# Ten places instead of six for the rows of an indirect gather, from its 257th row set on

## The chip, the cores and the metric

One core of a Trainium2 chip runs the whole program. The metric is the device time of one execution in microseconds (us), the median of several runs.

## The reference, cut to what matters

The layer is an encoder block: three token mixers, then PEER, a retrieval of single-neuron experts, and a final norm. The change acts in PEER. All is float32, for 512 tokens of 1024 numbers.

```python
# token mixers (HGRN2 scan, short convolution, attention to 256 memory tokens)
x = x + token_mixers(rms_norm(x), mem, ...)          # merged @ w_out
# PEER: 8 heads, 128 x 128 product keys, 16 experts for each head and token
h = rms_norm(x)
q = (h @ w_q).reshape(T, 8, 2, 128)
s = einsum('thpd,hpkd->thpk', q, sub_keys)
top_s, top_i = top_k(s, 16)
cand = top_s[:, :, 0, :, None] + top_s[:, :, 1, None, :]
best_s, best_pos = top_k(cand, 16)                    # -> expert_idx
gate = softmax(best_s)
ub, vb = u[expert_idx], v[expert_idx]                 # tables of 16384 x 1024
act = gelu(einsum('td,thkd->thk', h, ub))
x = x + einsum('thk,thkd->td', gate * act, vb)
return rms_norm(x)
```

## The kernel before

The 512 tokens are four tiles of 128, and each tile has 128 slots (8 heads x 16 experts), so there are 512 slots in all. For one slot GpSimd issues an indirect DMA that brings 128 rows of 8 KB (u and v of the expert side by side, 1 MB) to one of six places in SBUF; VectorE takes the dot products with u, ScalarE the gelu and a diagonal matrix of weights, and TensorE multiplies that with v and adds it up in PSUM. A place is taken again when TensorE has counted `used` for its slot. The mixers work on two halves of 256 tokens. The program is one list of steps (`plan`), which every engine follows in order; slots (`gather` steps) are laid between the steps of the second half's mixers, between the queries, keys and top-k of tiles 2 and 3 (slots 256 to 380 or so), and the last 130 or so come with no other work between them. The index list of a group of 16 slots has to be ready (`idx_done`) before its gathers are issued.

Of the kernel before, what the change touches and what calls it, by code (L numbers as in the profile page):

```python
# [17 lines left out]
ALU = mybir.AluOpType  # L18
ACT = mybir.ActivationFunctionType
AX_X = mybir.AxisListType.X  # L20

P = 128
T = 512
D = 1024
# [4 lines left out]
HALVES = T // HALF  # L29
NMEM = 256  # L30
H = 4
CH = 64
NCH = T // CH
BW = 512
# [6 lines left out]
TOP = 16  # L41
SLOTS = PH * TOP
RING = 6
QH = 8
HQ = PH // QH

# [19 lines left out]
BRANCH_ORDER = (1, 2, 0)  # L66
# [205 lines left out]
def build(nc, a, out):  # L272
# [19 lines left out]
    with ExitStack() as ctx:  # L292
        def sb(name, shape, dt=F32):
            return ctx.enter_context(nc.sbuf_tensor(name, shape, dt))

        def sem(name):
            return ctx.enter_context(nc.semaphore(name))
# [9 lines left out]
        g_fin = sb("g_fin", [P, D])  # L307
        hT = sb("hT", [P, KD, T])
        W = sb("W", [P, WSLOTS, KD * WCOLS])
        mkT = sb("mkT", [P, H, NMEM])  # L310
        mv = sb("mv", [P, NMEM // P, BW])
        oT = sb("oT", [P, H, T])

        ys = sb("ys", [P, 4096])
# [12 lines left out]
        tmp = sb("tmp", [P, 2, HALF])  # L327
        qpT = sb("qpT", [P, 2, HALF])
        tiny = sb("tiny", [P, 32])
        acts = sb("acts", [P, 3, RING])  # L330
        diag = sb("diag", [P, RING, P])

        junk = qpT[:, :, :].rearrange("p c t -> p (c t)").bitcast(BF16)

# [61 lines left out]
        x_nat, opened = sem("x_nat"), sem("opened")  # L396
        ssq_done, h2_done = sem("ssq_done"), sem("h2_done")
        gd_done, ge_done, idx_done, gate_done = sem("gd_done"), sem("ge_done"), sem("idx_done"), sem("gate_done")
        landed = [sem(f"landed{i}") for i in range(RING)]
        dot, gel, wgt, dia, used = sem("dot"), sem("gel"), sem("wgt"), sem("dia"), sem("used")  # L400
        drained, fsq, fdone, out_done = sem("drained"), sem("fsq"), sem("fdone"), sem("out_done")
        top1_done, lb_diff = sem("top1_done"), sem("lb_diff")
# [8 lines left out]
        def n_of(r, key):  # L411
            return place[r][key] + 1
# [15 lines left out]
        outn = out.rearrange("b (t p) n -> (b t) p n", p=P)  # L428


        def land_count(g):
            return 16 * (g // RING + 1)

        block = ctx.enter_context(nc.Block())

# [40 lines left out]
        @block.gpsimd  # L476
        def _(pool):
            for t in range(NT):
                for k in range(SLOTS):
                    g = t * SLOTS + k  # L480
                    if k % (SLOTS // QH) == 0:
                        pool.wait_ge(idx_done, QH * t + k // (SLOTS // QH) + 1)
                    pool.wait_ge(used, g + 1)
                    pool.indirect_dma_start(ring[:, g % RING, :], None, a["uv"],  # L484
                                            bass.IndirectOffsetOnAxis(ap=idx[:, t, k:k + 1], axis=0))\
                        .then_inc(landed[g % RING], 16)


        @block.tensor
        def _(pe):  # L490
# [19 lines left out]
            def products(t, k):  # L510

                g = t * SLOTS + k
                s = g % RING
                pe.wait_ge(dia, g + 1)
                for c in range(2):
                    last = mm(wide[:, 512 * c:512 * c + 512], diag[:, s, :], ring[:, s, D + 512 * c:D + 512 * c + 512],  # L516
                              start=False, stop=False, skip_group_check=True)
                last.then_inc(used, 1)

            for step in tensor_order(steps):  # L520
# [125 lines left out]
                elif kind == "turn_p":  # L646
                    _, f, h = step
                    u = H * f + h
                    if u >= 1:
                        pe.wait_ge(y2_done, u)  # L650
                    else:
                        pe.wait_ge(o_kept, H)
                    pe.wait_ge(pnorm, u + 1)
                    for m in range(2):
                        for t in range(TPH):
                            last = nc.tensor.transpose(tp[:, m * HALF + t * P:m * HALF + t * P + P],
                                                       prob[:, t, m * P:m * P + P], ident)
                    last.then_inc(p_turned, 1)
                elif kind == "values":
                    _, f, h = step  # L660
                    u = H * f + h
                    pe.wait_ge(pT_done, u + 1)
                    for m in range(2):
                        last = mm(tp[:, 0:HALF], mv[:, m, h * P:h * P + P], probT[:, m, :], start=(m == 0), stop=(m == 1))
                    last.then_inc(pv_made, 1)
                elif kind == "wout":
                    _, f, b, t = step
                    w = need_weights(step, 0)
                    pe.wait_ge(B_free, n_of("B", ("branch", f, BRANCH_ORDER[-1], 3, 1, "br")))
                    r, key = pieces[0]  # L670
                    bank = open_piece(r, key)
                    project(r, key, bank[:, 0:WCOLS], lambda k: merged[:, k, t * P:t * P + P], lambda k: w[:, k, :])
                elif kind == "turn":
                    _, f, t = step
                    for g, (r, key) in enumerate(pieces):
                        bank = open_piece(r, key)
                        pe.wait_ge(h2_done, TPH * f + t + 1)
                        for k in range(4):
                            last = nc.tensor.transpose(bank[:, k * P:k * P + P],
                                                       h2[:, TPH * f + t, (4 * g + k) * P:(4 * g + k + 1) * P], ident)  # L680
                        last.then_inc(A_full, 1)
                elif kind == "query":
                    _, f, b, c = step
                    w = need_weights(step, 0)
                    pe.wait_ge(A_free, n_of("A", ("turn", f, TPH - 1, 1)))
                    r, key = pieces[0]
                    bank = open_piece(r, key)
                    project(r, key, bank[:, 0:HALF], lambda k: w[:, k, c * P:c * P + P], lambda k: merged[:, k, :])
                elif kind == "keys":
                    _, f, b = step  # L690
                    pe.wait_ge(late_in, 48)
                    for c, (r, key) in enumerate(pieces):
                        hp = 2 * b + c
                        bank = open_piece(r, key)
                        pe.wait_ge(A_free, n_of("A", ("query", f, b, c)))
                        for t in range(TPH):
                            last = mm(bank[:, t * P:t * P + P], qpT[:, c, t * P:t * P + P], keys[:, hp * NK:hp * NK + NK],
                                      start=True, stop=True)
                        last.then_inc(A_full, 1)
                elif kind == "open":  # L700
                    t = step[1]
                    if t == 0:
                        pe.wait_ge(st_done, 2 * H)
                        pe.sem_inc(used, RING)
                    else:
                        pe.wait_ge(drained, t)
                    pe.wait_ge(B_free, n_of("B", ("wout", t // TPH, 3, TPH - 1)))
                    for c in range(2):
                        last = mm(wide[:, 512 * c:512 * c + 512], ident, x2[:, t % TPH, 512 * c:512 * c + 512],
                                  start=True, stop=False, skip_group_check=True)  # L710
                    last.then_inc(opened, 1)
                elif kind == "gather":
                    _, t, k, n = step
                    for i in range(n):
                        products(t, k + i)
# [3 lines left out]
        def _(act):  # L719
# [13 lines left out]
            def spread_gate(g):  # L733

                t, k = divmod(g, SLOTS)
                act.wait_ge(gate_done, QH * t + k // (SLOTS // QH) + 1)
                act.wait_ge(used, g + 1)
                af(diag[:, g % RING, :], ident, ACT.Copy, scale=gate[:, t, k:k + 1]).then_inc(wgt, 1)  # L738

            def weigh(g):  # L740

                s = g % RING
                act.wait_ge(dot, g + 1)
                af(acts[:, 1, s:s + 1], acts[:, 0, s:s + 1], ACT.Gelu).then_inc(gel, 1)  # L744
                act.wait_ge(wgt, g + 1)
                act.wait_ge(gel, g + 1)
                af(diag[:, s, :], diag[:, s, :], ACT.Copy, scale=acts[:, 1, s:s + 1]).then_inc(dia, 1)  # L747
# [187 lines left out]
        def _(dve):  # L935
            done = [0]
            ve = nc.vector
# [17 lines left out]
            def dots(t, k, n):  # L955
                for i in range(n):
                    g = t * SLOTS + k + i
                    s = g % RING
                    dve.wait_ge(landed[s], land_count(g))

                    ve.tensor_tensor_reduce(ring[:, s, 0:D], ring[:, s, 0:D], h2[:, t, :], 1.0, 0.0, ALU.mult, ALU.add,  # L961
                                            acts[:, 0, s:s + 1]).then_inc(dot, 1)

            for step in steps:
# [236 lines left out]
                    dots(t, k, n)  # L1201
                elif kind == "drain":
                    t = step[1]
                    dve.wait_ge(used, RING + (t + 1) * SLOTS)
                    dve.wait_ge(dot, (t + 1) * SLOTS)
                    ve.tensor_copy(h2[:, t, :], wide[:, :]).then_inc(drained, 1)
                elif kind == "last":
# [41 lines left out]
```

## Time and profile before

| | before |
| --- | --- |
| median of 3 runs | 2061.41 us (2057.93 to 2064.15) |
| the profiled execution's time | 2069.17 us |
| its span | 2067.4 us |
| PE busy | 1799.0 us (87%) |
| VectorE busy | 1102.8 us (53%) |
| ScalarE busy | 815.9 us (39%) |
| GpSimd busy | 552.3 us (27%) |
| queue of the gather | 536.90 MB, 65.4% of 16 engines' span |
| queue of the weights | 104.39 MB, 13.4% |
| a gather from issue to landing | 9.6 us (median of 512) |
| mean granted TensorE clock | 0.958 |

A share of busy time is a mean over stages that have different limits, so a stretch is read by itself. The chain of waits that ended last is 54% PE, 21% DMA and 14% VectorE.

### The profile page before, as it was taken

How to read it: one execution, taken by the hardware profiler on the slowest of the kernel's cores; microseconds unless marked ns; L12 is line 12 of the kernel's file. 1: busy time of each engine (PE TensorE's matmuls, PEld its weight loads, DVE VectorE, ACT ScalarE, POOL GpSimd, SP SyncE). 2: the span in 40 equal slices, each digit the busy share in tenths (PEclk: the TensorE clock that was granted, in tenths of full speed). 3: DMA queues.
4: the chain of work that ended last, by engine and by line, in shares of the span. 5: the costliest groups of instructions: out<-in, count | busy, mean ns of one | idle time of the engine just before them, and what ended most of it. 6: DMA issues, size and time to landing. Idle time of an engine off the chain costs nothing.

```text
span 2067.4 us, 18957 instructions
## 1 busy us (share of the span) xinstructions
PE 1799.0 (87%) x5776; PEld 1066.6 (52%) x5776; DVE 1102.8 (53%) x2941; ACT 815.9 (39%) x2080; POOL 552.3 (27%) x516
## 2 busy tenths in 40 slices
PE   7999898998888889888999999879987768787786
PEld 5458787887544444344567666535552323222222
DVE  3004534113776888845533443566778887554444
ACT  2113225102443444455555553444444544433333
POOL 0000000001243334323333223333333334333332
PEclk9999999999999999999999999999999889999999
DMA  5322222354999999988999999999999999999997
GB/s 228 109 68 95 72 76 88 126 189 158 393 366 357 382 394 397 389 338 315 369 355 366 353 367 411 351 381 373 376 362 355 354 364 387 420 421 422 421 421 302
DMA packets 92949, 644.60 MB, mean 312 GB/s; under 512 B 10288, under 2 KB 11440, under 8 KB 16944
## 3 DMA queue, kind: packets, MB, share of 16 engines
q0 software_dynamic: 73728, 536.90, 65.4%
q1 hardware_dynamic: 18544, 104.39, 13.4%
q10 hardware_dynamic: 576, 2.10, 0.3%
q8 instruction: 46, 0.75, 0.1%
q14 instruction: 55, 0.45, 0.1%
HBM read 641.26 MB, written 2.10 MB: 311 GB/s over the span
## 4 chain that ended last, share of the span: by engine, by line
PE 54%; DMA 21%; DVE 14%; ACT 6%; issue 4%; POOL 1%; ACTq 0%; DVEq 0%; SPq 0%; POOLq 0%
PE bank L507 29%; PE wide L516 21%; DMA arena<-in_uv,arena 21%; DVE arena L961 4%; DVE arena L1147 2%; DVE arena L1144 2%; DVE arena L1166 1%; ACT diag L747 1%; PE wide L615 1%; DVE ys L1151 1%; POOL arena L484 1%; ACT acts L744 1%; PE bank L529 1%; PE bank L631 1%; ACT arena L817 0%
## 5 line engine op out<-in xcount | busy, mean ns | idle before, releaser
L516 PE MATMUL wide<-arena,diag 128*128 128x512 f32 x2048 | 999.7, 632 | 213.8 <-ACT diag L747 213.7
L484 POOL DMA_INDIRECT arena<-in_uv,arena x512 | 552.1, 1078 | 1492.5 <-PE wide L516 949.5
L961 DVE CUSTOM_DVE_ANT_0 arena<-arena 128x1024 f32<-128x1024 f32 x512 | 614.8, 1223 | 353.8 <-DMA arena<-in_uv,arena 352.6
L516 PEld LDWEIGHTS wide<-arena,diag 128*128 128x128 f32 x2048 | 392.2, 200 | 758.9 <-ACT diag L747 383.9
L507 PE MATMUL bank<-hT,W 128*128 128x256 f32 (+2 forms) x1600 | 408.2, 411 | 6.9 <-ACT ys L838 4.5
L507 PEld LDWEIGHTS bank<-hT,W 128*128 128x128 f32 x1600 | 309.4, 194 | 110.3 <-issue 74.0
L744 ACT ACTIVATE acts<-acts 128x1 f32<-128x1 f32 x512 | 102.7, 200 | 617.3 <-DVE acts L961 616.7
L747 ACT ACTIVATE diag<-diag,acts 128x128 f32<-128x128 f32 x512 | 205.6, 401 | 48.7 <-ACT acts L744 1.9
L738 ACT ACTIVATE diag<-cst,arena 128x128 f32<-128x128 f32 x512 | 198.2, 387 | 0.1
L507 PE MATMUL bank<-mx,W 128*128 128x256 f32 x512 | 115.2, 379 | 0.7 <-ACT mx L897 0.7
L507 PEld LDWEIGHTS bank<-mx,W 128*128 128x128 f32 x512 | 97.1, 190 | 25.6 <-issue 13.8
L1105 DVE TENSOR_TENSOR gsb<-gsb,bank 128x256 f32<-128x256 f32 x32 | 13.5, 421 | 152.6 <-PE bank L507 152.6
L507 PE MATMUL bank<-ys,W 128*128 128x256 f32 x384 | 90.7, 379 | 0.0
L744 ACT ACT_TABLE_LOAD x68 | 87.2, 1283 | 1.2
L507 PEld LDWEIGHTS bank<-ys,W 128*128 128x128 f32 x384 | 73.0, 190 | 9.9
L876 ACT ACTIVATE gsb<-bank 128x256 f32<-128x256 f32 x48 | 18.3, 383 | 141.6 <-PE bank L507 141.5
L1010 DVE TENSOR_TENSOR_SCAN arena<-arena 128x512 f32<-128x512 f32 x4 | 4.9, 1225 | 129.6 <-ACT arena L799 116.0
L507 PE MATMUL bank<-W,mx 128*128 128x256 f32 x256 | 56.8, 379 | 1.1 <-issue 1.1
L507 PEld LDWEIGHTS bank<-W,mx 128*128 128x128 f32 x256 | 48.6, 190 | 11.4 <-issue 5.3
L904 ACT ACTIVATE qpT<-bank 128x256 f32<-128x256 f32 x32 | 12.2, 381 | 93.0 <-PE bank L507 93.0
L961 DVE DVE_READ_ACCUMULATOR2_ANT acts<- 128x1 f32 x512 | 42.5, 83 | 0.0
L916 ACT ACT_TABLE_LOAD x32 | 41.1, 1283 | 0.6
(154 smaller groups left out, 1060.3 us busy)
## 6 DMA issues: line engine op xcount, KB each, us to landing
W<-in_w_in SPq DMA_DIRECT2D x52, 1024.0 KB, 5.0
W<-in_w_pq SPq DMA_DIRECT2D x16, 1024.0 KB, 6.9
W<-in_w_br SPq DMA_DIRECT2D x24, 512.0 KB, 5.8
W<-in_w_out SPq DMA_DIRECT2D x8, 1024.0 KB, 7.8
arena<-in_uv,arena POOLq DMA_INDIRECT x512, 9.6
W<-in_w_kv SPq DMA_DIRECT2D x4, 1024.0 KB, 13.3
hT<-in_xT SPq DMA_DIRECT2D x4, 512.0 KB, 9.4
arena<-in_x SPq DMA_DIRECT2D x4, 512.0 KB, 6.2
```

The costliest lines, as they stand in the source:

```text
L484: pool.indirect_dma_start(ring[:, g % RING, :], None, a["uv"], bass.IndirectOffsetOnAxis(ap=idx[:, t, k:k + 1], axis=0))\
L507: last = mm(outp, lhs(k), rhs(k), start=(k == 0), stop=(k == kc - 1))
L516: last = mm(wide[:, 512 * c:512 * c + 512], diag[:, s, :], ring[:, s, D + 512 * c:D + 512 * c + 512], start=False, stop=False, skip_group_ ...
L529: last = mm(bank[:, 0:n], ones, sq[:, k, :], start=(k == 0), stop=(k == KD - 1))
L615: last = mm(wide[:, n * P:n * P + P], kdn[d][:, n // 2, n % 2, :], v[:, n // 2, h * P:h * P + P], start=True, stop=True)
L738: af(diag[:, g % RING, :], ident, ACT.Copy, scale=gate[:, t, k:k + 1]).then_inc(wgt, 1)
L744: af(acts[:, 1, s:s + 1], acts[:, 0, s:s + 1], ACT.Gelu).then_inc(gel, 1)
L747: af(diag[:, s, :], diag[:, s, :], ACT.Copy, scale=acts[:, 1, s:s + 1]).then_inc(dia, 1)
L916: af(bq, bq, ACT.Exp).then_inc(ge_done, 1)
L961: ve.tensor_tensor_reduce(ring[:, s, 0:D], ring[:, s, 0:D], h2[:, t, :], 1.0, 0.0, ALU.mult, ALU.add, acts[:, 0, s:s + 1]).then_inc(dot, 1)
L1144: tick(ve.max(value[:, i, o_:o_ + 8], source(i)))
L1147: tick(ve.max_index(where[:, i, o_:o_ + 8], value[:, i, o_:o_ + 8], source(i)))
```

## The change

The gather's ring has six places for slots 0 to 255 and ten from slot 256 on. The four further places are two halves of `hT` (the normed input), `oT` (the output of the scan) and the memory of `mkT` and `mv`, which are now one tensor. `diag` and `acts`, which each have an entry for a place, grow from six to ten. The first four gathers of the wide ring wait for the last matmuls that read the old contents; later ones wait for the slot that was last in their place. `used` starts from 1 in place of 6, and the waits are renumbered to match. The memory set aside for the descriptors of dynamic DMA is set to 8192.

```diff
@@ -41,6 +41,9 @@
 TOP = 16
 SLOTS = PH * TOP
 RING = 6
+WIDER = 10
+WIDE_FROM = 256
+SECOND = (6, 7, 8, 9, 4, 5, 0, 1, 2, 3)
 QH = 8
 HQ = PH // QH
 
@@ -307,8 +310,9 @@
         g_fin = sb("g_fin", [P, D])
         hT = sb("hT", [P, KD, T])
         W = sb("W", [P, WSLOTS, KD * WCOLS])
-        mkT = sb("mkT", [P, H, NMEM])
-        mv = sb("mv", [P, NMEM // P, BW])
+        mem_kv = sb("mem_kv", [P, 2 * D])
+        mkT = mem_kv[:, 0:H * NMEM].rearrange("p (h m) -> p h m", h=H)
+        mv = mem_kv[:, D:2 * D].rearrange("p (m e) -> p m e", m=NMEM // P)
         oT = sb("oT", [P, H, T])
 
         ys = sb("ys", [P, 4096])
@@ -327,8 +331,8 @@
         tmp = sb("tmp", [P, 2, HALF])
         qpT = sb("qpT", [P, 2, HALF])
         tiny = sb("tiny", [P, 32])
-        acts = sb("acts", [P, 3, RING])
-        diag = sb("diag", [P, RING, P])
+        acts = sb("acts", [P, 3, WIDER])
+        diag = sb("diag", [P, WIDER, P])
 
         junk = qpT[:, :, :].rearrange("p c t -> p (c t)").bitcast(BF16)
 
@@ -396,7 +400,7 @@
         x_nat, opened = sem("x_nat"), sem("opened")
         ssq_done, h2_done = sem("ssq_done"), sem("h2_done")
         gd_done, ge_done, idx_done, gate_done = sem("gd_done"), sem("ge_done"), sem("idx_done"), sem("gate_done")
-        landed = [sem(f"landed{i}") for i in range(RING)]
+        landed = [sem(f"landed{i}") for i in range(WIDER)]
         dot, gel, wgt, dia, used = sem("dot"), sem("gel"), sem("wgt"), sem("dia"), sem("used")
         drained, fsq, fdone, out_done = sem("drained"), sem("fsq"), sem("fdone"), sem("out_done")
         top1_done, lb_diff = sem("top1_done"), sem("lb_diff")
@@ -428,8 +432,30 @@
         outn = out.rearrange("b (t p) n -> (b t) p n", p=P)
 
 
+        rows_at = [ring[:, i, :] for i in range(RING)]
+        rows_at += [hT[:, 4 * i:4 * i + 4, :].rearrange("p k t -> p (k t)") for i in range(2)]
+        rows_at += [oT[:, :, :].rearrange("p h t -> p (h t)"), mem_kv[:, :]]
+
+        def spot(g):
+            return g % RING if g < WIDE_FROM else SECOND[(g - WIDE_FROM) % WIDER]
+
         def land_count(g):
-            return 16 * (g // RING + 1)
+            return 16 * sum(spot(i) == spot(g) for i in range(g + 1))
+
+        def wait_free(engine, g):
+
+            if g < RING:
+                engine.wait_ge(used, 1)
+            elif g < WIDE_FROM:
+                engine.wait_ge(used, 1 + g - RING + 1)
+            elif g < WIDE_FROM + WIDER - RING:
+                engine.wait_ge(A_full, n_of("A", ("branch", 1, BRANCH_ORDER[-1], 3, 1, "gate")))
+                engine.wait_ge(y0_done, H * HALVES)
+                engine.wait_ge(pv_made, H * HALVES)
+            elif g < WIDE_FROM + WIDER:
+                engine.wait_ge(used, 1 + g - (WIDER - RING) - RING + 1)
+            else:
+                engine.wait_ge(used, 1 + g - WIDER + 1)
 
         block = ctx.enter_context(nc.Block())
 
@@ -480,10 +506,10 @@
                     g = t * SLOTS + k
                     if k % (SLOTS // QH) == 0:
                         pool.wait_ge(idx_done, QH * t + k // (SLOTS // QH) + 1)
-                    pool.wait_ge(used, g + 1)
-                    pool.indirect_dma_start(ring[:, g % RING, :], None, a["uv"],
+                    wait_free(pool, g)
+                    pool.indirect_dma_start(rows_at[spot(g)], None, a["uv"],
                                             bass.IndirectOffsetOnAxis(ap=idx[:, t, k:k + 1], axis=0))\
-                        .then_inc(landed[g % RING], 16)
+                        .then_inc(landed[spot(g)], 16)
 
 
         @block.tensor
@@ -510,10 +536,10 @@
             def products(t, k):
 
                 g = t * SLOTS + k
-                s = g % RING
+                s = spot(g)
                 pe.wait_ge(dia, g + 1)
                 for c in range(2):
-                    last = mm(wide[:, 512 * c:512 * c + 512], diag[:, s, :], ring[:, s, D + 512 * c:D + 512 * c + 512],
+                    last = mm(wide[:, 512 * c:512 * c + 512], diag[:, s, :], rows_at[s][:, D + 512 * c:D + 512 * c + 512],
                               start=False, stop=False, skip_group_check=True)
                 last.then_inc(used, 1)
 
@@ -701,7 +727,7 @@
                     t = step[1]
                     if t == 0:
                         pe.wait_ge(st_done, 2 * H)
-                        pe.sem_inc(used, RING)
+                        pe.sem_inc(used, 1)
                     else:
                         pe.wait_ge(drained, t)
                     pe.wait_ge(B_free, n_of("B", ("wout", t // TPH, 3, TPH - 1)))
@@ -734,12 +760,12 @@
 
                 t, k = divmod(g, SLOTS)
                 act.wait_ge(gate_done, QH * t + k // (SLOTS // QH) + 1)
-                act.wait_ge(used, g + 1)
-                af(diag[:, g % RING, :], ident, ACT.Copy, scale=gate[:, t, k:k + 1]).then_inc(wgt, 1)
+                wait_free(act, g)
+                af(diag[:, spot(g), :], ident, ACT.Copy, scale=gate[:, t, k:k + 1]).then_inc(wgt, 1)
 
             def weigh(g):
 
-                s = g % RING
+                s = spot(g)
                 act.wait_ge(dot, g + 1)
                 af(acts[:, 1, s:s + 1], acts[:, 0, s:s + 1], ACT.Gelu).then_inc(gel, 1)
                 act.wait_ge(wgt, g + 1)
@@ -955,10 +981,10 @@
             def dots(t, k, n):
                 for i in range(n):
                     g = t * SLOTS + k + i
-                    s = g % RING
+                    s = spot(g)
                     dve.wait_ge(landed[s], land_count(g))
 
-                    ve.tensor_tensor_reduce(ring[:, s, 0:D], ring[:, s, 0:D], h2[:, t, :], 1.0, 0.0, ALU.mult, ALU.add,
+                    ve.tensor_tensor_reduce(rows_at[s][:, 0:D], rows_at[s][:, 0:D], h2[:, t, :], 1.0, 0.0, ALU.mult, ALU.add,
                                             acts[:, 0, s:s + 1]).then_inc(dot, 1)
 
             for step in steps:
@@ -1201,7 +1227,7 @@
                     dots(t, k, n)
                 elif kind == "drain":
                     t = step[1]
-                    dve.wait_ge(used, RING + (t + 1) * SLOTS)
+                    dve.wait_ge(used, 1 + (t + 1) * SLOTS)
                     dve.wait_ge(dot, (t + 1) * SLOTS)
                     ve.tensor_copy(h2[:, t, :], wide[:, :]).then_inc(drained, 1)
                 elif kind == "last":
@@ -1240,7 +1266,7 @@
         "uv": _np.concatenate([g["peer_u"][0], g["peer_v"][0]], axis=1),
     }
     arrays = {k: _np.ascontiguousarray(v_) for k, v_ in arrays.items()}
-    nc = _bacc.Bacc("TRN2", target_bir_lowering=False, num_devices=1)
+    nc = _bacc.Bacc("TRN2", target_bir_lowering=False, num_devices=1, dynamic_dma_scratch_size=8192)
     args = {k: nc.dram_tensor(f"in_{k}", v_.shape, F32, kind="ExternalInput").ap() for k, v_ in arrays.items()}
     out = nc.dram_tensor("out_y", (1, T, D), F32, kind="ExternalOutput").ap()
     build(nc, args, out)
```

## Rows read from the trace of the kernel before

**Rows 1.** Busy time by stretch: us, busy by engine, clock, DMA share, GB/s.

```profile
core 0: us, PE busy (x) PEld busy (x) DVE busy (x) ACT busy (x) POOL busy (x), PEclk, DMA share, GB/s
...
1420.00:1460.00 40.00, 36.12 (x110) 20.74 (x111) 31.26 (x90) 20.44 (x57) 13.32 (x13) 0.96 1.01 411
1460.00:1500.00 40.00, 38.24 (x126) 22.30 (x125) 28.11 (x88) 17.78 (x54) 16.54 (x16) 1.00 0.94 361
...
1660.00:1720.00 60.00, 42.49 (x82) 17.05 (x83) 52.82 (x187) 27.49 (x74) 23.38 (x20) 0.89 0.92 361
...
1760.00:2050.00 290.00, 228.34 (x462) 78.93 (x461) 143.09 (x233) 107.16 (x350) 107.65 (x113) 0.99 1.01 421
```

**Rows 2.** Waits from 1345 to 1720 us: total, times, longest.

```profile
POOL arena L484 <- PE wide L516: 226.2, 114, 9.9
...
DVE arena L961 <- DMA arena<-in_uv,arena: 64.8, 44, 3.6
```

**Rows 3.** The chain that ended last, from 1340 us: start, us, what.

```profile
1431.82 8.10 DMA arena<-in_uv,arena
...
```

## The prediction
> The gathers set the pace here. Once nothing else is left to do, the DMA engines are full and move 421 GB/s, and 113 slots take 290 us, about 2.5 us each of 1 MB [rows 1]. There, four more places can bring nothing. The change can pay only from slot 256, near 1345 us, to about 1720 us, where the slots lie between queries, keys and top-k. In that stretch the DMA share is mostly 0.92 to 0.94 and the rate near 361 GB/s, with one stretch at 411 [rows 1].
>
> GpSimd waits there 226.2 us of 375 for TensorE to free a place, once for 9.9 us, and VectorE then waits 64.8 us for landings [rows 2]. The chain that ended last goes through a whole landing of 8.10 us after a burst of other work [rows 3]: six places are full after 15 us of transfer, so a long top-k or a run of projections stops the queue. Ten places let it run 25 us ahead.
>
> The sum: 375 us at about 365 GB/s are 137 MB. At 411 to 421 GB/s they would take 326 to 334 us, so 41 to 49 us is the ceiling; VectorE's 64.8 us of waiting would allow it. VectorE is busy 52.82 of 60 us near the end of the stretch [rows 1] and the index lists come just ahead of their slots, so I expect about half, 23 us. Against it stands no added work on any engine, and the new waits for the mixers are met long before slot 256. The last 130 slots keep their 2.5 us each.
>
> The strongest way to the other side is that the halved descriptor memory holds fewer gathers in flight, so that GpSimd issues late from slot 0 on and the share falls by a further 1% over the 1450 us of gathers: the kernel would then take about 2075 us if the wider ring gave nothing.
>
> I predict 2038 us, with 2022 to 2058 as the range. The chances are 0.80 for faster by over 0.3%, 0.12 for within 0.3%, and 0.08 for slower by over 0.3%.

## The result and the profile after

The changed kernel took 2032.26 us (median of 4 runs, 2025.23 to 2033.97) against 2062.78 us before (2057.93 to 2065.55, 4 runs beside it). The ratio is 0.9839, with a 95% interval of 0.9817 to 0.986, so the kernel is 1.4 to 1.8% faster, by about 30.5 us. The profiled execution has a span of 2030.5 us; before it was 2067.4.

Busy time of VectorE is 1099.1 us after and 1102.8 before, and the gather's queue moved the same 536.90 MB. No work was taken away: what went is waiting. The busy time by stretch of the kernel after shows it, cut at times that answer to those of [rows 1]:

```profile
core 0: us, PE busy (x) PEld busy (x) DVE busy (x) ACT busy (x) POOL busy (x), PEclk, DMA share, GB/s
...
1420.00:1460.00 40.00, 38.40 (x127) 22.61 (x126) 29.04 (x88) 18.83 (x60) 17.87 (x14) 1.00 1.01 420
1460.00:1500.00 40.00, 36.82 (x113) 20.45 (x112) 33.29 (x118) 18.49 (x52) 17.84 (x16) 1.00 1.01 420
...
1620.00:1660.00 40.00, 27.15 (x57) 11.19 (x56) 37.88 (x132) 20.85 (x52) 14.99 (x14) 0.91 0.94 386
...
1740.00:2010.00 270.00, 213.42 (x434) 73.36 (x432) 132.00 (x214) 95.93 (x321) 100.38 (x104) 1.00 1.01 421
```

From 1420 to 1500 us the DMA engines are now as full as they are at the end, at 420 GB/s (411 and 361 before). In the top-k of tile 3 they still are not: 0.94 and 386 GB/s, with VectorE busy 37.88 of 40 us. The last stretch moves 421 GB/s in either kernel.

The whole stretch that the change acts on, before and then after:

```profile
1345.00:1720.00 375.00, 302.97 (x788) 151.21 (x787) 291.31 (x973) 164.91 (x456) 137.51 (x126) 0.92 0.93 366
```

```profile
1340.00:1690.00 350.00, 292.29 (x788) 148.66 (x787) 288.82 (x973) 164.52 (x456) 148.42 (x130) 0.94 0.98 402
```

The waits of the kernel after from 1340 to 1690 us (total, times, longest) answer to [rows 2]. First those of all engines, then VectorE's own:

```profile
POOL arena L510 <- PE wide L542: 88.9, 64, 7.9
...
POOL hT L510 <- PE wide L542: 44.9, 13, 5.5
...
POOL oT L510 <- PE wide L542: 29.9, 11, 5.6
...
POOL mem_kv L510 <- PE wide L542: 7.6, 12, 0.8
```

```profile
DVE arena L1170 <- ACT ys L936: 29.5, 6, 5.7
DVE arena L987 <- DMA arena<-in_uv,arena: 9.2, 9, 1.3
...
DVE mem_kv L987 <- DMA mem_kv<-in_uv,arena: 1.2, 1, 1.2
```

VectorE's waits for landings fell from 64.8 to 10.4 us. A new one took part of their place: 29.5 us in which top-k waits for its scores, which ScalarE copies out of PSUM behind TensorE's queries and keys. GpSimd's waits for a place fell from 226.2 to 171.3 us; they are harmless while the DMA engines are full, as from 1420 to 1500 us. In the top-k of tile 3 (1560 to 1720 us before, 1540 to 1690 us after) VectorE waited for landings as follows before, and not at all after:

```profile
DVE arena L961 <- DMA arena<-in_uv,arena: 11.4, 8, 2.9
```

In the chain of the kernel before, a landing of 8.10 us stood in the period from 1431.82 us [rows 3]. One period of the chain after (start, us, what) has none; it runs through TensorE, a top-k and a dot product behind it, and back:

```profile
1440.29 3.70 PE wide L542 x8
1443.99 3.45 PE bank L533 x16
1447.44 3.43 PE wide L542 x8
1450.87 3.45 PE bank L533 x16
1454.33 3.43 PE wide L542 x8
1457.76 0.91 PE bank L723 x8
1458.69 0.39 ACT ys L936
1459.10 0.50 DVE arena L1170 x2
...
1465.20 1.12 DVE arena L987
1466.66 0.41 ACT diag L773
1467.11 3.70 PE wide L542 x8
```

The period is 1467.11 - 1440.29 = 26.8 us for ten slots. Before, three such periods, from one start of a top-k to the third after it, are 85.2 us, or 28.4 us for ten slots:

```profile
1412.79 0.48 DVE L1144 MAX8 arena<-ys 128x8 f32<-128x128 f32 x2
...
1497.95 0.48 DVE L1144 MAX8 arena<-ys 128x8 f32<-128x128 f32 x2
```

The clock does not explain this: the last of these three periods took 28.2 us, and TensorE's granted clock was 1.00 (its level of 2.4 GHz) from 1465 to 1505 us.

To place the gain, I count the 512 dot products of the gather in VectorE's timeline and take the start of some. Those of slots 256, 326, 384 and 400, of the kernel before and then of the kernel after (start, duration, operation):

```profile
1359.29 1.21 DVE L961 CUSTOM_DVE_ANT_0 arena<-arena 128x1024 f32<-128x1024 f32 x1
...
1569.64 1.22 DVE L961 CUSTOM_DVE_ANT_0 arena<-arena 128x1024 f32<-128x1024 f32 x1
...
1737.02 1.22 DVE L961 CUSTOM_DVE_ANT_0 arena<-arena 128x1024 f32<-128x1024 f32 x1
...
1774.77 1.22 DVE L961 CUSTOM_DVE_ANT_0 arena<-arena 128x1024 f32<-128x1024 f32 x1 [1.26 <-DMA arena<-in_uv,arena]
```

```profile
1354.15 1.22 DVE L987 CUSTOM_DVE_ANT_0 hT<-hT,arena 128x1024 f32<-128x1024 f32 x1
...
1552.01 1.22 DVE L987 CUSTOM_DVE_ANT_0 hT<-hT,arena 128x1024 f32<-128x1024 f32 x1
...
1707.55 1.22 DVE L987 CUSTOM_DVE_ANT_0 arena<-arena 128x1024 f32<-128x1024 f32 x1
...
1737.65 1.23 DVE L987 CUSTOM_DVE_ANT_0 arena<-arena 128x1024 f32<-128x1024 f32 x1 [1.26 <-DMA arena<-in_uv,arena]
```

The differences, in us, for these two and for the kernels of the next section (all from one profiled execution each):

| kernel | slots 0-250 | 256-326 (queries, keys, top-k of tile 2) | 326-384 (top-k of tile 3) | 384-400 (opening of tile 3) | 400-511 |
| --- | --- | --- | --- | --- | --- |
| before | 828.7 | 210.4 | 167.4 | 37.8 | 280.0 |
| after: ten places from 256 | 824.6 | 197.9 | 155.5 | 30.1 | 280.2 |
| six places throughout | 827.2 | 212.8 | 166.1 | 37.5 | 279.9 |
| ten places from 382 | 820.9 | 211.3 | 167.4 | 36.4 | 279.9 |
| seven places from 256 | 820.7 | 199.2 | 156.0 | 37.0 | 279.0 |
| eight places from 256 | 823.4 | 198.7 | 154.4 | 34.6 | 279.4 |
| ten from 256, six again from 386 | 827.1 | 198.0 | 155.6 | 36.8 | 281.8 |
| ten from 256, more work on VectorE in tile 3 | 827.0 | 198.7 | 173.6 | 27.6 | 279.5 |

Between slots 256 and 400 the kernel after is 12.5 + 11.9 + 7.7 = 32 us shorter. The scatter there is small: the three kernels that run slots 256 to 384 with six places took 377.7 to 378.9 us for them. Up to slot 250, where the orders of work are the same, the eight traces scatter from 820.7 to 828.7 us; the 4 us by which the changed kernel is ahead there are inside that scatter.

The last column but one can be seen in the dot products themselves. After, eight follow each other at once from slot 384 on, and the ninth waits for its rows; before, the third already does (after, then before):

```profile
1715.56 1.22 DVE L987 CUSTOM_DVE_ANT_0 arena<-arena 128x1024 f32<-128x1024 f32 x1
...
1717.05 1.23 DVE L987 CUSTOM_DVE_ANT_0 arena<-arena 128x1024 f32<-128x1024 f32 x1 [0.26 <-DMA arena<-in_uv,arena]
```

```profile
1738.16 1.22 DVE L961 CUSTOM_DVE_ANT_0 arena<-arena 128x1024 f32<-128x1024 f32 x1
...
1739.70 1.23 DVE L961 CUSTOM_DVE_ANT_0 arena<-arena 128x1024 f32<-128x1024 f32 x1 [0.31 <-DMA arena<-in_uv,arena]
```

### The profile page after: what moved, and what is told of

Its sections match the earlier page's. It is cut to its first block, busy times and chain, and to the rows that moved or that the text cites. A ratio compares the mean times of both kernels' runs of the same rounds, so it can differ in the third digit from the quotient of the medians.

```text
span 2030.5 us, 18965 instructions
## 1 busy us (share of the span) xinstructions
PE 1782.9 (88%) x5776; PEld 1063.3 (52%) x5776; DVE 1099.1 (54%) x2941; ACT 815.0 (40%) x2080; POOL 563.7 (28%) x516
## 3 DMA queue, kind: packets, MB, share of 16 engines
q0 software_dynamic: 73728, 536.90, 65.8%
## 4 chain that ended last, share of the span: by engine, by line
PE 55%; DMA 18%; DVE 17%; ACT 5%; issue 3%; POOL 0%; DVEq 0%; ACTq 0%; SPq 0%; POOLq 0%
PE bank L533 30%; PE wide L542 21%; DMA arena<-in_uv,arena 18%; DVE arena L987 4%; DVE arena L1173 2%; DVE arena L1170 2%; DVE arena L1192 1%; ACT diag L773 1%; PE wide L641 1%; DVE ys L1177 1%; DVE hT L987 1%; PE bank L555 1%; DVE arena L1215 1%; DVE arena L1217 1%; PE bank L657 1%
## 5 line engine op out<-in xcount | busy, mean ns | idle before, releaser
L542 PE MATMUL wide<-arena,diag 128*128 128x512 f32 x1632 | 781.3, 624 | 150.7 <-ACT diag L773 150.4
L510 POOL DMA_INDIRECT arena<-in_uv,arena x408 | 447.7, 1097 | 1264.9 <-PE wide L542 710.6
L987 DVE CUSTOM_DVE_ANT_0 arena<-arena 128x1024 f32<-128x1024 f32 x408 | 487.9, 1222 | 231.8 <-DMA arena<-in_uv,arena 230.8
L542 PEld LDWEIGHTS wide<-arena,diag 128*128 128x128 f32 x1632 | 310.9, 198 | 566.8 <-issue 301.5
L542 PE MATMUL wide<-hT,diag 128*128 128x512 f32 x208 | 105.9, 647 | 27.7 <-ACT diag L773 27.7
L510 POOL DMA_INDIRECT hT<-in_uv,arena x52 | 63.9, 1229 | 96.6 <-PE wide L542 87.5
L542 PEld LDWEIGHTS wide<-hT,diag 128*128 128x128 f32 x208 | 40.2, 204 | 88.4 <-ACT diag L773 52.4
L987 DVE CUSTOM_DVE_ANT_0 hT<-hT,arena 128x1024 f32<-128x1024 f32 x52 | 62.4, 1221 | 28.2 <-DMA hT<-in_uv,arena 28.2
L542 PE MATMUL wide<-oT,diag 128*128 128x512 f32 x104 | 51.8, 621 | 9.1 <-ACT diag L773 9.1
```

The source lines that it names most:

```text
L510: pool.indirect_dma_start(rows_at[spot(g)], None, a["uv"], bass.IndirectOffsetOnAxis(ap=idx[:, t, k:k + 1], axis=0))\
L542: last = mm(wide[:, 512 * c:512 * c + 512], diag[:, s, :], rows_at[s][:, D + 512 * c:D + 512 * c + 512], start=False, stop=False, skip_gro ...
L987: ve.tensor_tensor_reduce(rows_at[s][:, 0:D], rows_at[s][:, 0:D], h2[:, t, :], 1.0, 0.0, ALU.mult, ALU.add, acts[:, 0, s:s + 1]).then_inc( ...
```

## The experiments

The first four ran together on one chip, the last two on another, each time beside the kernel before, so they are compared by their ratios to it.

### Six places, the rest of the edit kept

```diff
-WIDE_FROM = 256
+WIDE_FROM = 4096
```

> The changed kernel with six places for all 512 slots; the joined tensor, the new waits, the larger diag and acts and the descriptor memory of 8192 stay. Theory 1 (the four places make the whole gain, by letting the queue run on through bursts of other work): the time goes back to that of the kernel before, 2055 to 2066 us, and the stretch from slot 256 takes its 375 us again. Rival (part of it comes from the rest of the edit, since slot 256 was already 4.5 us earlier in the trace of the changed kernel): the time stays about 4.5 us under the kernel before, near 2058, or lower still if the rest of the edit does more than that.

It took 2068.24 us against 2069.99, a ratio of 0.9998 (0.9982 to 1.0014). The row of the whole stretch is close to that of the kernel before (364 GB/s against 366):

```profile
1345.00:1720.00 375.00, 301.91 (x784) 151.24 (x784) 289.87 (x971) 163.76 (x454) 141.43 (x126) 0.90 0.93 364
```

The rival's 4.5 us would be a ratio of 0.9978, just outside the interval, so it falls: the joined tensor, the renumbered waits and the smaller descriptor memory are together worth less than 0.2% either way. The gain of 1.6% is the four places.

### Ten places from slot 382 only

```diff
-WIDE_FROM = 256
+WIDE_FROM = 382
```

> Ten places from slot 382 on in place of 256, so that the queries, keys and top-k of tiles 2 and 3 run with six. Theory 1: the gain of slots 256 to 384, about 25 us of the 30, is lost, and what is left is the 5 to 8 us gained while tile 3 is opened: 2053 to 2059 us. Rival (the wide ring is worth its time in the last 130 slots, by deeper queueing): most of the gain stays, 2035 to 2042 us.

The ratio was 0.9982 (0.9972 to 0.9992), 2066.03 us against 2069.99. Nearly all of the gain is lost. What is left, about 4 us, is a little less than the 5 to 8 expected, and slots 384 to 400 took 36.4 us: of the dot products from slot 384 on, only three follow each other at once, where eight do with the places offered from slot 256, so places that are first offered at slot 382 come too late to be filled ahead. Slots 400 to 511 took 279.9 us, as with six places (280.0), so deeper queueing does nothing for the last slots.

### Eight places

```diff
-WIDER = 10
+WIDER = 8
-SECOND = (6, 7, 8, 9, 4, 5, 0, 1, 2, 3)
+SECOND = (6, 7, 4, 5, 0, 1, 2, 3)
```

> Eight places from slot 256 in place of ten. Theory 1 (a burst of other work outlasts the 15 us that six places take to fill; each place is worth 2.5 us more of it): two places give half of the gain or a little more, since short bursts are covered first: 2040 to 2048 us. Rival (the gain comes whole with the first place or two, a fixed round trip is hidden): 2032 to 2036 us.

The ratio was 0.9833 (0.9816 to 0.9849), 2036.29 us against 2069.99. That can't be told from ten places (0.9839), and it is outside what the place-by-place theory gave. The trace has slots 256 to 384 at 198.7 + 154.4 us, as ten places have; only the opening of tile 3 takes 34.6 us in place of 30.1, a difference that the times of the whole kernel don't resolve.

### Ten places, and six again for the last tile

```diff
+BACK = 386
 def spot(g):
+    if g >= BACK:
+        return SECOND[WIDER - RING + (g - BACK) % RING]
...
-            elif g < WIDE_FROM:
+            elif g < WIDE_FROM or g >= BACK:
                 engine.wait_ge(used, 1 + g - RING + 1)
```

> Ten places for slots 256 to 385, and six again from 386 on. Theory 1: the stretch to slot 384 keeps its 25 us, and the last 126 slots go at 2.5 us each as in either kernel; only the run-ahead that ten places carry over the opening of tile 3 is spent, 4 slots or up to 10 us: 2032 to 2042 us. Rival (the last slots need the ten places for their pace): over 2045 us, with more than 2.5 us for each of the last slots.

The ratio was 0.9862 (0.9846 to 0.9879), 2042.25 us against 2069.99; the interval overlaps that of ten places (0.9817 to 0.986), so the loss of about 5 us is small against the noise of the times. Slots 256 to 384 kept their gain, the last 111 slots took 281.8 us, and the opening of tile 3 took 36.8 us, which is what six places take. One row of busy time by stretch and one of GpSimd's waits from 1690 to 1710 us show where the run-ahead went. GpSimd issued next to nothing while TensorE used up the slots that lay ready.

```profile
1690.00:1710.00 20.00, 16.54 (x33) 7.08 (x32) 14.43 (x35) 9.95 (x27) 3.79 (x5) 0.83 0.65 262
```

```profile
POOL arena L513 <- PE wide L545: 17.4, 5, 14.3
```

### Seven places

```diff
-WIDER = 10
+WIDER = 7
-SECOND = (6, 7, 8, 9, 4, 5, 0, 1, 2, 3)
+SECOND = (6, 4, 5, 0, 1, 2, 3)
```

> Seven places from slot 256. The eight-place kernel had ratio 0.983 where the place-by-place theory wanted 0.988 to 0.992, so that size fell. If only a short shortfall is to be covered and the first place covers most of it, the ratio is 0.984 to 0.988 and slots 256 to 326 take about 200 us (210.4 with six, 198.7 with eight). If the run-ahead is worth its time place by place, seven stand near the middle between six and eight: ratio 0.990 to 0.994, and about 205 us for those slots.

The ratio was 0.9863 (0.9836 to 0.9891), 2038.38 us against 2066.6. Slots 256 to 326 took 199.2 us. One place more than six gives nearly the whole gain of the stretch with other work, and nothing at the opening of tile 3 (37.0 us). VectorE's waits from 1340 to 1690 us (total, times, longest) show that a wait may stay and cost next to nothing:

```profile
DVE arena L987 <- DMA arena<-in_uv,arena: 32.6, 27, 2.6
```

With seven places it still waits 32.6 us for landings in the old places and 4.6 us for the new one, yet most periods of ten slots in tile 2 take 26.8 us as with ten places. Its waits for scores are 4.4 us there, where with ten places they are 29.5: what it doesn't wait for a landing, it waits for the scores.

### More work on VectorE, with ten places

The comparison in the index lookup of tile 3 is made three times; the same numbers are written each time.

```diff
-                        link(ve.tensor_tensor(eq, iota, posf, ALU.is_equal))
+                        for _ in range(3 if t == 3 else 1):
+                            link(ve.tensor_tensor(eq, iota, posf, ALU.is_equal))
```

> Ten places as in the change, and in each of the eight index lookups of tile 3 the comparison with the slot numbers is made three times instead of once: 16 more operations of 1.03 us on VectorE, 16.5 us in all. Theory (with ten places VectorE sets the pace of slots 326 to 384, and this is why the gain stops short of the ceiling): these slots take 155.5 + 16.5 = 172 us, and the kernel is 14 to 17 us longer than the changed one, ratio about 0.991. Rival (the DMA engines set the pace there too, at a share of 0.96, and VectorE has slack): these slots stay at 155 to 161 us and the ratio at 0.984 to 0.986.

The ratio was 0.9908 (0.9879 to 0.9938), 2049.79 us against 2066.6. Slots 326 to 384 took 173.6 us, 18.1 more than in the changed kernel for 16.5 us of added work, and the busy time in that stretch is

```profile
1558.00:1731.00 173.00, 123.00 (x232) 49.70 (x232) 158.84 (x517) 74.36 (x198) 65.00 (x59) 0.87 0.93 357
```

So the added work comes out whole in the time of its stretch: there VectorE sets the pace once the ring is wide. About 14 us of it (0.9908 against 0.9839) reach the end; the opening of tile 3 gave 2.5 us back (27.6 against 30.1 us), since the ring was fuller when it came: ten dot products followed each other at once, where eight did in the changed kernel.

## Why the prediction was right, and where a step of it was off

The forecast was 2038 us, 23 us less than the 2061.41 us measured before, with 2022 to 2058 as the range. The kernel took 2032.26 us, 30.5 us less than the 2062.78 us measured beside it. The cause was as forecast; of the terms of its sum, one was right and one, the last tile, was put at nothing and was worth 7.7 us.

**The main cause.** The gain comes from keeping the DMA engines fed while VectorE and TensorE have other work. With six places, the queue ran dry in the stretch of queries, keys and top-k: VectorE waited 64.8 us there for landings, and the engines moved 366 GB/s on average from 1345 to 1720 us. With ten, VectorE waited 10.4 us for landings, the rate was 402 GB/s from 1340 to 1690 us, and slots 256 to 384 took 353.4 us instead of 377.8. With the whole edit in place but six places throughout, the ratio to the kernel before was 0.9998 (0.9982 to 1.0014); with the ten places offered only from slot 382 it was 0.9982. So the four places, offered in that stretch, are the cause, and the 32 us between slots 256 and 400 account for the 30.5 us of the medians. (The two profiled executions are 36.9 us apart; nearly all of the rest lies ahead of slot 256, inside the scatter there.)

**The term for the stretch with other work.** The forecast took half of a ceiling of 41 to 49 us (the 137 MB of the stretch moved at 411 to 421 GB/s, which at 421 is 325 us and not its 326, a slip without consequence), 23 us. The traces show 24.4 us: right. One of its reasons for the half was that VectorE is nearly full in the top-k of tile 3. That was shown: 16.5 us of work added to it made those slots 18.1 us longer, and the changed kernel's trace has no wait of VectorE for a landing there. The other was that index lists come just ahead of their slots. In the changed kernel GpSimd waited 13.9 us for the list of slots 272 to 287, once, but the DMA share was 1.01 and 0.97 in the two stretches of 20 us from 1360 to 1400 us around it, so no run shows that the lists cost anything. What the forecast did not name is the limit in tile 2: once landings no longer hold it up, a loop from TensorE's queries and keys through ScalarE to VectorE's top-k, one dot product and back to TensorE takes 26.8 us for ten slots, against 28.4 before. TensorE's clock doesn't explain the difference, as one of the periods before ran at a granted clock of 1.00 and took 28.2 us. The loop is where much of the saved waiting went: VectorE waited 54.4 us less for landings, and 29.5 us for scores instead, which it had not waited for before. The DMA engines' own limit is close behind this loop: from 1340 to 1540 us they moved 412 GB/s of the 421 that they reach, so without the loop at most 4 us more could be had there (an estimate: 200 us times 412/421 is 196 us). That the loop and not the DMA engines set the pace is read from the traces and not tested by a change to the loop: with eight places the engines moved 394 GB/s there, and the same periods took 26.8 us.

**The term for the last tile, which was mis-sized.** The forecast said that the last 130 slots keep their 2.5 us each and that four places bring nothing there. For slots 400 to 511 this holds: 280.2 us after, 280.0 before. But slots 384 to 400 took 30.1 us instead of 37.8, and these 7.7 us are what the forecast fell short by (23 us against 30.5). Before slot 384, VectorE is held up by the top-k of tile 3, and then waits for the last products of tile 2 and copies them out; meanwhile the wide ring keeps landing rows. After that eight dot products follow each other at 1.14 us, where with six places only two do and the rest come at 2.5 us. With ten places up to slot 385 and six again from slot 386, this part took 36.8 us, as with six places, and the kernel had a ratio of 0.9862 (0.9846 to 0.9879) against 0.9839 (0.9817 to 0.986); the traces show the loss clearly, while the intervals of the whole kernel's times overlap.

**The run-ahead, whose size was argued wrongly.** The forecast said that a long burst stops the queue after 15 us and that ten places let it run 25 us. The direction is right, but the stretch with other work doesn't need 25 us: seven places took 199.2 + 156.0 us for slots 256 to 384, eight 198.7 + 154.4, ten 197.9 + 155.5, against 210.4 + 167.4 with six. One place, 2.5 us of run-ahead, closes nearly the whole gap, because the next limits (the loop in tile 2, VectorE in tile 3) are close behind. Only at the opening of tile 3 are the places worth something one by one: 37.8, 37.0, 34.6 and 30.1 us for six, seven, eight and ten, from one trace each. By time alone, neither seven (0.9863, interval 0.9836 to 0.9891) nor eight (0.9833, 0.9816 to 0.9849) can be told from ten.

**The way in which it might have become slower.** The forecast feared that the smaller memory for DMA descriptors would hold back gathers from slot 0 on. It did not: the changed kernel with six places throughout, and that memory, had a ratio of 0.9998 (0.9982 to 1.0014) to the kernel before. The Trainium skill, "SBUF — State Buffer", section "SBUF size: 192, 224, or 256?", calls this memory the carveout for the ring of descriptors and puts it at 16 KiB a partition; with 8192 in its place this kernel was no slower. How small it may be is not shown here.

**The floor.** Slots 400 to 511 go at 2.5 us each in every variant, whether six or ten places wait for them, and the DMA engines move 417 to 421 GB/s meanwhile. The Trainium skill, "DMA: Bandwidth & Descriptors", section "Bandwidth", has 425 GB/s for a 16 MB transfer and a fabric limit of 435; the 421 GB/s of the changed kernel agree with the first within 1%, with gathers of 1 MB queued behind each other. The same section puts the memory side at about 358 GB/s a core when both cores of a pair stream; here one core runs, and the measured 421 decides.

## What to carry to other kernels

Size a prefetch ring by the stretch where its consumers are interrupted, not by the one where the queue is already full: there six and ten places ran at the same 2.5 us a slot. When a wait is removed, look for the next limit just behind it, since it caps what more buffers give: here one more place took nearly all of the gain beside other work, and by the traces the rest was worth something only at a handover between tiles. Memory whose contents are dead by then can be the ring's, and a variant with the whole edit but the old ring size tells cheaply whether the rest of the edit matters.

## What the runs showed that I had not expected

- With seven places VectorE's wait of 32.6 us for landings in the old places remained and cost under 2 us: slots 256 to 384 took 355.2 us with it and 353.4 us with ten places, where that wait was 9.2 us.
- At a handover, a buffer that is full is worth its transfer time only if the consumer can drain it faster than it is filled: here the dot products ran at 1.14 us against 2.5 us for a landing.
